# Decay differences and turned y on ScalarE, norm's weight folded into the output weights

### Which function is being tuned?

```python
# c_mixer, per group of 8 heads (4 groups of 512 channels)
xbc, new_conv = causal_conv(xbc, conv_state, conv_w, conv_b)     # 4 taps
xbc = jax.nn.silu(xbc)
# ssd_scan, per chunk:
acum = jnp.cumsum(dtc * A, axis=1)
seg = acum[:, :, None] - acum[:, None, :]                        # decay differences
lm = jnp.exp(jnp.where(causal, seg, -jnp.inf))
y = einsum(cb, lm, dtc, xc) + einsum(cc, S) * jnp.exp(acum)[..., None]
# then
y = y + d_skip * xs
y = y * jax.nn.silu(z)
y = rms_norm(y, g_y)            # over the 512 channels of a group, weight g_y
return x + y @ w_out
```

### Which lines change?

The decay differences move from VectorE to ScalarE: min(acb - dtk, 0) is computed as relu(dtk - acb), and the exponential takes it with a scale of -1. ScalarE also copies the turned y, and no longer multiplies it by g_y; that weight is multiplied into the rows of the output weights when these are split. ScalarE's copy of the channels is cut in two so that the turned y goes between, and the load of the next decays waits for the exponential.

```diff
 load_ac (SyncE):
-                done(sp, s["ed_made"], before)
-                done(sp, s["eac_made"], before)
+                done(sp, s["e_made"], before)
                 done(sp, s["xdt_made"], before)
...
 ScalarE:
+            def decays(x, before):
+
+                R = x.R
+                done(act, s["intra_full"], before)
+                for h in range(HPG):
+                    ins = A(ed[0:R, h, 0:R], acb[0:R, h, 0:R], ACT.Relu, scale=-1.0, bias=dtk[0:R, HPG + h:HPG + h + 1])
+                ins.then_inc(s["ed_made"], 1)
+                done(act, s["ed_made"], x)
+                A(ed[0:R, :, 0:R], ed[0:R, :, 0:R], ACT.Exp, scale=-1.0).then_inc(s["e_made"], 1)
+
+            def turned(x, before):
+                done(act, s["ytr_full"], x)
+                done(act, s["y_out"], before, 16)
+                A(yT[:, :, 0:x.R], B_YT[:, :].rearrange("p (k r) -> p k r", k=4)[:, :, 0:x.R], ACT.Copy).then_inc(s["yT_made"], 1)
...
-                done(act, s["ed_made"], cur)
-                A(ed[0:R, :, 0:R], ed[0:R, :, 0:R], ACT.Exp).then_inc(s["e_made"], 1)
+                decays(cur, prv)
                 if prv is not None:
                     norm(prv)
                 if cur.half is not None:
                     tanh(cur.half)
                 if nxt is not None:
                     gate(nxt, prv)
-                if nxt is not None and nxt.half is not None and not cur.sample:
-                    channels(nxt.half)
+                h = nxt.half if nxt is not None and not cur.sample else None
+                if h is not None:
+                    channels(h, 0)
+                if prv is not None:
+                    turned(prv, earlier(prv))
+                if h is not None:
+                    channels(h, 1)
...
 VectorE:
-            def decays(x):
-
-                R = x.R
-                done(dve, s["ac_in"], x, 32)
-                for h in range(HPG):
-                    ins = V.tensor_scalar(ed[0:R, h, 0:R], acb[0:R, h, 0:R], dtk[0:R, HPG + h:HPG + h + 1], 0.0,
-                                          ALU.subtract, ALU.min)
-                ins.then_inc(s["ed_made"], 1)
...
-            def turned(x, before):
-                R, g = x.R, x.g
-                done(dve, s["ytr_full"], x)
-                done(dve, s["y_out"], before, 16)
-                V.tensor_tensor(yT[:, :, 0:R], B_YT[:, :].rearrange("p (k r) -> p k r", k=4)[:, :, 0:R],
-                                bc(c["vec"][:, V_GY + 4 * g:V_GY + 4 * g + 4], R), ALU.mult).then_inc(s["yT_made"], 1)
...
 project_c, splitting the output weights:
-                        nc.scalar.activation(high[n][:, k, :], raw[n][:, k, :], ACT.Copy).then_inc(s["w_high"], 1)
+                        nc.scalar.activation(high[n][:, k, :], raw[n][:, k, :], ACT.Copy, scale=c["vec"][:, V_GY + k:V_GY + k + 1]).then_inc(s["w_high"], 1)
...
-                        V.tensor_tensor(low_half[n][:, k, :], raw[n][:, k, :], high[n][:, k, :].bitcast(F32), ALU.subtract).then_inc(s["w_low"], 1)
+                        V.scalar_tensor_tensor(low_half[n][:, k, :], raw[n][:, k, :], c["vec"][:, V_GY + k:V_GY + k + 1],
+                                               high[n][:, k, :].bitcast(F32), ALU.mult, ALU.subtract).then_inc(s["w_low"], 1)
```

More of the change, by code:

```diff
@@ L1920, in gate, with channels @@
                 A(zs[x.buf][0:x.R, :], B_Z[0:x.R, :], ACT.Tanh, scale=0.5).then_inc(s["z_tanh"], 1)
-            def channels(h):
+            def decays(x, before):
[10 more added lines that the diff above has]
+                A(yT[:, :, 0:x.R], B_YT[:, :].rearrange("p (k r) -> p k r", k=4)[:, :, 0:x.R], ACT.Copy).then_inc(s["yT_made"], 1)
+            def channels(h, part):
                 v = h.v
-                act.wait_ge(s["tail_set"], v + 1)
+                if part == 0:
+                    act.wait_ge(s["tail_set"], v + 1)
                 if h.first:
-                    for n, i in enumerate(h.slots):
+                    for n in ((0, 1), (2,))[part]:
+                        i = h.slots[n]
                         act.wait_ge(s["uj_full"], 3 * v + n + 1)
@@ L1929, in channels @@
                         A(ub[:, i, UP:UW], B_U[n % 2][:, DEC:DEC + 2 * P], ACT.Copy).then_inc(s["uj_made"], 1)
-                else:
+                elif part == 0:
                     act.wait_ge(s["uj_full"], 3 * v + 2)
                     A(ub[:, h.lo:h.lo + 2, UP:UW], B_U[0][:, :].rearrange("p (j r) -> p j r", j=2), ACT.Copy).then_inc(s["uj_made"], 2)
+                else:
                     act.wait_ge(s["uj_full"], 3 * v + 3)
@@ L1980, in start @@
                 h = Half(0, 0, 0, True, 0)
-                channels(h)
+                channels(h, 0)
+                channels(h, 1)
                 first_tap(h, None)
@@ L1984, in start @@
                 gate(first, None)
-                channels(first.half)
+                channels(first.half, 0)
+                channels(first.half, 1)
             def step(cur, nxt, prv):
@@ L2021, in end @@
                 norm(last)
+                turned(last, earlier(last))
             steps(act, start, step, end)
@@ L2111, in scan @@
                 cw.tile(x.u)
+                done(dve, s["ac_in"], x, 32)
                 done(dve, s["xtr_full"], x)
@@ L2124, in scan @@
                                 ALU.mult).then_inc(s["m_made"], 1)
-                if alone(x):
-                    turned(before, earlier(before))
                 V.tensor_tensor(heads(xd[0:R, :]), heads(B_XT[0:R, :]), bc(c["dskip"][0:R, g * HPG:(g + 1) * HPG], PC), ALU.mult).then_inc(s["xd_made"], 1)
@@ L2164, in step @@
                     heads_sum(prv)
-                decays(cur)
                 if prv is not None:
@@ L2174, in step @@
                     activated(h)
-                if prv is not None and not alone(cur):
-                    turned(prv, earlier(prv))
                 scan(cur, prv, nxt)
@@ L2194, in end @@
                 norm(last)
-                turned(last, earlier(last))
             steps(dve, start, step, end)
```

### What does the profiler show before the change?

How to read it: one execution, slowest core, us unless ns; L and a number is a source line. 1 busy time by engine, 2 the same in 40 slices (tenths; PEclk the granted TensorE clock), 3 DMA queues, 4 the chain that set the end, 5 groups by cost and what they waited for, 6 DMA issues and landing times. The chain is left out here.

```text
span 2880.4 us, 43439 instructions
## 1 busy us (share of the span) xinstructions
PE 2697.3 (94%) x15644; PEld 2214.6 (77%) x15644; DVE 1713.2 (59%) x3924; ACT 1285.4 (45%) x2651; POOL 45.4 (2%) x165
## 2 busy tenths in 40 slices
PE   6999999699999985999989999899999999699999
PEld 3788887377777764788868888788877888378887
DVE  3344344555666554688887788787887878621111
ACT  4455555445554543455544455444554444411000
POOL 0000000100000000000000000000000000000000
PEclk9999999899999997999989999999999999699999
DMA  4221221423333334523344334333334332322221
GB/s 175 108 92 69 89 91 64 146 99 112 130 123 122 114 129 145 142 86 88 104 126 117 96 99 136 109 104 102 89 104 137 92 103 74 123 83 108 96 87 60
DMA packets 272054, 307.84 MB, mean 107 GB/s; under 512 B 49943, under 2 KB 206106, under 8 KB 269754
## 3 DMA queue, kind: packets, MB, share of 16 engines
q1 hardware_dynamic: 269938, 300.73, 32.8%
q10 hardware_dynamic: 1992, 5.48, 0.5%
HBM read 221.85 MB, written 84.30 MB: 106 GB/s over the span
## 5 line engine op out<-in xcount | busy, mean ns | idle before, releaser
L2235 PE MATMUL bank<-h_high,region 128*128 128x256 f32 (+1 forms) x3072 | 592.4, 293 | 8.0 <-DMA h_low<-h1T_low_d 8.0
L2235 PEld LDWEIGHTS bank<-h_high,region 128*128 128x128 f32 x3072 | 490.0, 191 | 45.5 <-issue 30.8
L2235 PE MATMUL bank<-h_low,region 128*128 128x256 f32 (+1 forms) x1536 | 437.6, 285 | 0.0
L2235 PEld LDWEIGHTS bank<-h_low,region 128*128 128x128 f32 x1536 | 292.7, 191 | 0.0
L2060 DVE SCALAR_TENSOR_TENSOR conv_acc<-u,convw,conv_acc 128x256 f32<-128x256 f32 (+1 forms) x576 | 247.1, 484 | 25.5 <-ACT conv_acc L1942 23.1
L2226 PE MATMUL bank<-wz_high,h_high 128*128 128x512 f32 (+1 forms) x544 | 224.7, 413 | 4.8 <-DVE region L2151 4.6
L2452 PE MATMUL bank<-region,yT_high 128*128 128x512 f32 (+1 forms) x544 | 212.6, 391 | 4.2 <-DVE yT_low L2418 4.2
L2226 PE MATMUL bank<-region,h_high 128*128 128x512 f32 (+1 forms) x544 | 216.4, 398 | 0.0
L2226 PE MATMUL bank<-wz_high,h_low 128*128 128x512 f32 (+1 forms) x544 | 216.2, 397 | 0.0
L2426 DVE TENSOR_TENSOR x_in<-x_in,bank 128x512 f32<-128x512 f32 (+1 forms) x34 | 23.3, 686 | 272.9 <-PE bank L2452 272.9
L1497 PE MATMUL bank<-region,h0T_high 128*128 128x512 f32 (+1 forms) x544 | 175.5, 404 | 4.0 <-DMA h0T_low<-h0T_low_d 4.0
(11 more groups left out here) (308 smaller groups left out, 5766.7 us busy)
## 6 DMA issues: line engine op xcount, KB each, us to landing
h_high<-h1T_high_d SPq DMA_DIRECT2D x64, 512.0 KB, 6.0
h_low<-h1T_low_d SPq DMA_DIRECT2D x64, 512.0 KB, 6.6
acb<-acT SPq DMA_DIRECT2D x64, 512.0 KB, 3.9
yT<-yT_t SPq DMA_DIRECT2D x64, 256.0 KB, 3.6
yT_in<-yT SPq DMA_DIRECT2D x16, 1024.0 KB, 5.4
xin<-in_x_prompt SPq DMA_DIRECT2D x16, 512.0 KB, 3.6
h0T_high_d<-hT_high SPq DMA_DIRECT2D x16, 512.0 KB, 2.6
h0T_low_d<-hT_low SPq DMA_DIRECT2D x16, 512.0 KB, 3.5
```

What stands on the lines that cost most here:

```text
L2235: ins = M(out, wt[:, k, col:col + P], y[h.par][:, k, h.h0:h.h0 + h.n], start=(k == 0 and p == 0), stop=(k == KT - 1 and p == 2))
```

### What were the times without the change?

| what | value |
|---|---|
| time, median of 3 runs (lowest to highest) | 2879.8 us (2875.79 to 2881.73) |
| profiled execution, its own time | 2882.82 us |
| its span in the profile | 2880.4 us |
| granted TensorE clock, mean of the span | 0.965 of full |
| TensorE matmul busy | 2697.3 us (94%) |
| VectorE busy | 1713.2 us (59%) |
| ScalarE busy | 1285.4 us (45%) |
| decay differences, VectorE L2047, 8 of 128x128 in the step from 2000.05 us | 1.65 us |
| turned y, VectorE L2100, in the same step | 0.69 us |

### What was expected?

TensorE was taken to set layer C's pace, about 19 us a step; a 0.4 us stall less 0.2 us gained, over 60 full steps, 12 us, plus 1 to 2 us for scaled weights, gave 2893 us (2868 to 2920, 8 in 10).

### Faster or slower?

The kernel now needs 0.64% more time.

The changed kernel takes 2898.99 us (median of 5 runs, 2896.25 to 2900.22), the kernel before 2879.8 us: a ratio of 1.0064, with a 95% interval of 1.005 to 1.0077. It is 19 us slower.

What follows compares the result with a forecast made beforehand.

Steps and rivals of the forecast that it cites:

- the chain that was to lengthen: ScalarE's serial chain from norm's sum of squares to the SiLU in layer C, to take in eight 128x128 differences each step.
- the place of the loss: TensorE stalling where it turns x, some 0.4 us in each of 60 full steps of layer C.
- The size of a difference: One 128x128 difference with a bias on ScalarE: 0.3 us each, 2.5 us for eight.
- the strongest way to the other side: Bias costs nothing extra: difference 0.22 us, eight 1.8 us, chain within slack, 2869 us; faster by over 0.2% given 0.22.
- The growth of the chain: ScalarE's chain before the SiLU grows by about 2 us, after its 0.64 us wait for VectorE goes.
- The gain: The turned y leaves VectorE, where it held xdt back: about 0.2 us a step comes back.
- the multiplication: TensorE's 0.4 us stall at its turn of x, less 0.2 us gained: 0.2 us over 60 full steps, 12 us.
- The small term: The scale in the last weights' copies: about 0.1 us on each of the first 16, 1 to 2 us.

### Why was the prediction right in its sum, and wrong in where it lies?

The forecast was 2893 us with a range of 2868 to 2920 and slower as the likeliest side; measured were 2899 us, 19 us slower. The direction and the chain that was to lengthen held, the place of the loss did not.

Some words for what follows. A step is the work on one row tile; each of layer C's four groups has 17, tiles 0 (the sample) to 16. The steady steps are those of tiles 3 to 14, 48 in all. A change of group is the five steps of tiles 15, 16, 0, 1 and 2; there are three. The times of steps are from the profiled executions.

**Main cause.** Eight short relus on ScalarE stand in the serial chain that runs from norm's sum of squares over the exponential, norm's logarithm, VectorE's conv taps and the tanh to the SiLU, whose result TensorE must turn. They lengthen it by 1.73 us a step (the exponential starts 2.57 us after the short exponential ahead of it instead of 0.84). With the differences alone put back on VectorE the kernel took 2871.9 us instead of 2899.0; the kernel before with the differences alone moved took 2903.3 instead of 2881.0. That their length does it, not their place, is shown by one long relu of 1.05 us in the same place, which leaves out the bias: 2875.5 us.

**The size of a difference was right.** The prediction put a bias at about 0.08 us on top of the 0.21 us of a tanh, a difference at 0.3 us in a row of eight, and the eight at 2.5 us. They took 387 ns each and, overlapping, 2.44 us together. So the case named as the strongest way to the other side, that a bias adds nothing and the eight take 1.8 us, fell. The Trainium skill says the same in "ScalarE: Activation LUTs", section "What ACT_TABLE_LOAD costs": an ACTIVATE with a bias from a [128,1] operand takes about 280 ns plus 0.833 ns per element, and neighbours overlap by about 93 ns. For 128 elements that gives, as an estimate, 387 ns and 7 x 294 + 387 = 2445 ns; this trace agrees.

**The growth of the chain was nearly right.** About 2 us were forecast, 1.73 measured.

**The gain was right.** About 0.2 us a step was expected back from the turned y, at TensorE's wait for the gated z; that wait fell from 0.74 to 0.58 us. With the differences left on VectorE it showed in full: the steady steps took 927.3 us instead of 934.2.

**The step that failed** is the multiplication: a stall of 0.4 us less a gain of 0.2, "0.2 us a step, over 60 full steps 12 us". A stall of nearly that size came, but only in every other step, since the SiLUs of two steps make the channels of two tiles and TensorE needs both at the first tile: the steps of odd tiles took 19.21 us in the changed kernel and 18.87 with the differences put back on VectorE, 0.34 us more, and those of even tiles 18.85 in both. So stall and gain cancel in the steady steps: 935.8 us after and 934.2 before, 1.6 us in all. The loss lies at the three changes of group, which the sum took for steps like the others: 323.0 us instead of 307.8, with 1.5 us more at the last two steps of the layer. There ScalarE and VectorE split the next group's weights for about 7 us, TensorE runs ahead and already waited for norm and the SiLU before the change (1.95 and 2.90 us in one step), so there was no slack to take up the longer chain. With the differences on VectorE in the steps of tiles 15, 16, 0 and 1 of each group and on ScalarE in the other 52, the kernel took 2881.3 us, the time of before; the other way round it took 2894.8.

**The small term was right.** The scaled copies of the output weights were put at 1 to 2 us; from the end of layer C to the end of the program the trace has 392.6 us instead of 391.2.

The sum came out near by luck, because two errors offset each other: too much in the steady steps, nothing extra at the changes of group.

TensorE's granted clock has a part in the loss that the prediction did not have. At the changes of group TensorE's time without a multiplication rose from 39.6 to 46.8 us, and its busy time, with the same work, from 268.2 to 276.1 us. In one step of tile 15 only the waiting grew. The views by stretch of that step (stretch, length, busy us of PE, PEld, DVE, ACT and POOL with counts, granted clock, DMA share, GB/s), before:

```profile
1782.96:1808.14 25.18, 18.80 (x103) 13.81 (x102) 20.72 (x44) 14.55 (x29) 0.36 (x3) 0.86 0.57 180
```

and after:

```profile
1784.92:1811.24 26.32, 18.66 (x103) 13.62 (x102) 18.60 (x36) 17.37 (x38) 0.36 (x3) 0.87 0.55 172
```

The mean clock is 0.86 and 0.87, TensorE's busy time the same, and the step 1.14 us longer. In the steps of tile 0, which hold 6.8 of the 7.9 us of added busy time, it is the other way: their clock fell from 0.82, 0.78 and 0.82 to 0.67 at each change, and in the first of them, 1.9 us longer, TensorE was busy for 16.36 us instead of 13.09 and waited less. With the differences on VectorE in the four steps around each change, the busy time at the changes was 267.5 us and the rest 39.2, so both parts go with the longer chain there. How much either would cost without the other, and what held the clock down longer, is not shown.

### What carries over to other kernels?

Work that moves to an engine with idle time still costs if it lands inside the chain that the busiest engine waits for: look for the slack of the consumer at the place of the new work, not for the idle share of the engine. Here ScalarE was busy for 45% and had room, and the move of the differences still cost 27 us, while the rest of the change, the copy of the turned y behind the chain and the weight folded into the output weights, gained 9.

Read the slack in every kind of step, above all where a loop changes its group and other work crowds in: a slack of 1.6 us in one steady step said nothing of the steps at a change of group, which had none and paid 15 of the 19 us, nor of every other steady step, which did not need the late result at all. Where an operation is many short instructions, count its fixed time: eight of 128 elements with a bias took 2.44 us, one of 1024 without took 1.05.

### What did the runs show of the hardware?

At a change of group TensorE's transposes were slow after a wait, in both kernels. After 3.69 us of waiting the four turns of y took 1.09 us, where they took 0.63 after 1.95 us; the stretch by itself, in the changed kernel:

```profile
1791.80:1795.40 3.60, 1.09 (x4) 0.72 (x4) 2.62 (x5) 3.12 (x7) 0.36 (x3) 0.50 1.04 385
...
1799.40:1811.24 11.84, 10.31 (x61) 6.81 (x60) 10.01 (x17) 8.21 (x14) 0.00 (x0) 1.00 0.06 20
```

The granted clock was 0.50, the lower of its two levels (1.2 GHz), after the wait, and 1.00 (2.4 GHz) again in the later stretch, when TensorE had been multiplying. In the kernel before the same drop came with the next wait, 2.90 us long, and in this step the mean clock of the two kernels was the same. In the step of tile 0 at the first change it was not: TensorE waited 3.3 us for the SiLU in both, and the scan's 16 products behind that wait took 1.08 us at a granted clock of 0.99 in the kernel before and 1.91 us at 0.50 in the changed one.
